# The modulation vectors of the first projection: from TensorE column products to VectorE row sums

### What does this kernel compute?

```python
def modulation(c, c_ctx, w_ada, b_ada):       # w_ada: 1024 x 6144, conditions c and c_ctx: 1024
    m  = silu(c)     @ w_ada + b_ada           # six vectors of 1024: shift, scale, gate (attention), shift, scale, gate (ffn)
    mc = silu(c_ctx) @ w_ada + b_ada           # the same for the context tokens
    ...
u  = (rmsnorm(x)   * (1 + scale) + shift) @ w_in   # 512 x 1024 times 1024 x 2304
uc = (rmsnorm(ctx) * (1 + scale_c) + shift_c) @ w_in
```

### What was edited?

The 16 modulation panels are stored transposed, so that a panel holds 256 output features, 128 on the partitions twice, each with its 1024 weights in a row. Once, before the projection's last chunk of panel 0, TensorE spreads the two condition vectors over all partitions into banks 4 to 7. For each panel VectorE then runs four operations (two blocks of 128 outputs, two conditions): weights times condition, the row's sum into `mod`. The product itself is written where nobody reads it. The biases are added in three operations after the last panel. TensorE's small products, ScalarE's copies of the parts and VectorE's bias per panel go away in this stage. ScalarE now copies the context as well as the tokens.

```diff
+    unread = nc.alloc_sbuf_tensor_at("unread", [P, D], F32, offset=stats + 2 * 4 * TOK)
...
-        def te_ada(name, b):
...
-        def ac_ada(name, b):
...
-        def ve_ada(name):
...
+        def condition(q):
+
+            return PS[:, 4 + 2 * q:6 + 2 * q, :].rearrange("p b n -> p (b n)")
+
+        def te_conditions():
+
+            for q in range(2):
+                for k in range(NC):
+                    to = 4 + 2 * q + k // 4
+                    if k % 4 == 0:
+                        wait_bank(to)
+                        bank(to, V, "wi0", "ada", MOD // 2 - 1)
+                    t = te.transpose(PS[:, to, k % 4 * P:(k % 4 + 1) * P], cv[:, k, q:q + 1].broadcast_to([P, P]), EYE)
+            T.up(t, ("wi0", "conditions"))
+
+        def ve_ada_row_sums(panel):
+
+            m = panel - NC
+            if m == 0:
+                ve.wait_ge(*T[("wi0", "conditions")])
+            ve.wait_ge(*ada_landed[m % 2][("wi0", panel)])
+            rows_of = mix1[0]["ada"][m % 2].rearrange("p k n -> p (k n)")
+            for j in range(2):
+                weights = rows_of[:, j * D:(j + 1) * D]
+                if (panel, j) != (NC, 0):
+                    ve.wait_ge(*V[("wi0", "unread", 2 * panel + j - 1)])
+                for q, to in enumerate((unread[:], weights)):
+                    V.up(ve.scalar_tensor_tensor(to, weights, 1.0, condition(q), ALU.mult, ALU.mult,
+                                                 accum_out=mod[:, 0, 2 * panel + j, q:q + 1]),
+                         ("wi0", "ada", panel) if q else ("wi0", "unread", 2 * panel + j))
+
+        def ve_ada_rows(p, j):
+            if p and j < 2:
+                ve_ada_row_sums(NC + 2 * p + j - 2)
+
+        def ve_ada_biases():
+            ve.wait_ge(*V.now())
+            for at, to in ((2 * NC, SC_F), (SC_F, G_F), (G_F, MOD)):
+                bias = col("b_ada", at, to - at).unsqueeze(2).broadcast_to([P, to - at, 2])
+                V.up(ve.scalar_tensor_tensor(mod[:, 0, at:to, :], mod[:, 0, at:to, :], 1.0 if at == SC_F else 0.0, bias,
+                                             ALU.add, ALU.add))
...
-                back = T[(name, "parts", start + m - 2)] if m >= 2 else slots_used[m] if slots_used else None
+                back = V[(name, "ada", start + m - 2)] if m >= 2 else slots_used[m] if slots_used else None
...
+            if k == 7:
+                te_conditions()
...
-                        te_ada("wi0", b) if l == 0 else None, (2 if l else 1) if at == 0 else 0)
+                        start=(2 if l else 1) if at == 0 else 0)
...
+                    if l == 0:
+                        A.up(ac.activation(b["U"][:, m, SEQ:TOK], PS[:, 2 + j, 0:CTX], ACT.Copy), (name, "c", m))
...
-                ac_gemm(name, to - at, evac, ac_ada("wi0", b) if l == 0 else None)
+                ac_gemm(name, to - at, evac)
...
-                    if ctx:
+                    if ctx and l:
...
-                ve_gemm(name, to - at, evac, ve_ada("wi0") if l == 0 else None)
+                ve_gemm(name, to - at, evac, None if l else ve_ada_rows)
+            if l == 0:
+                ve_ada_biases()
...
-                gp.wait_ge(*T[("wi0", "parts", MOD // 2 - 2)])
+                gp.wait_ge(*V[("wi0", "ada", MOD // 2 - 2)])
...
+def row_panels(w):
+
+    return w.T.reshape(-1, 2, P, D).transpose(0, 2, 1, 3).reshape(-1, P, PANEL)
...
+    ada[NC:MOD // 2] = row_panels(a["w_ada"][0])[NC:MOD // 2]
```

More of the change, by code:

```diff
@@ L1230, in evac @@
                     if ctx:
-                        bank(2 + to, V, name, "c", m)
+                        bank(2 + to, V if l else A, name, "c", m)
                 ready = te_normed(f"wi{l}", True) if at == 0 else (lambda k: None)
@@ L1255, in evac @@
                          (name, "x", m))
+                    if l == 0:
+                        A.up(ac.activation(b["U"][:, m, SEQ:TOK], PS[:, 2 + j, 0:CTX], ACT.Copy), (name, "c", m))
                     if 2 * at + m == UG:
-                        ac.wait_ge(*V[project_key(l, "c", UK)])
+                        ac.wait_ge(*(V if l else A)[project_key(l, "c", UK)])
                         for x in range(2):
                             ac_head_squares(l, x)
-                ac_gemm(name, to - at, evac, ac_ada("wi0", b) if l == 0 else None)
+                ac_gemm(name, to - at, evac)
         def ve_project(l):
@@ L1326, in ve_fold @@
                 if l == 0:
-                    ve.wait_ge(*A[project_key(l, "x", c)])
+                    ve.wait_ge(*A[project_key(l, "c", c)])
             for at, n in ((0, SEQ), (SEQ, CTX))[:2 - l]:
@@ L1612, in gp_tables @@
             if l == 0:
-                gp.wait_ge(*T[("wi0", "parts", MOD // 2 - 2)])
+                gp.wait_ge(*V[("wi0", "ada", MOD // 2 - 2)])
             dft_landed.up(gp.dma_start(b["FX"][:], dft_x), f"fo{l}")
             if l == 0:
-                gp.wait_ge(*T[("wi0", "parts", MOD // 2 - 1)])
+                gp.wait_ge(*V[("wi0", "ada", MOD // 2 - 1)])
                 dft_landed.up(gp.dma_start(b["FC"][:], dft_c), f"fo{l}")
@@ L1713, in te_fourier @@
             for part, c in ("x", UV), ("c", UV):
-                te.wait_ge(*(V if part == "c" else A)[project_key(l, part, c)])
+                te.wait_ge(*(V if l and part == "c" else A)[project_key(l, part, c)])
             turned_values(0)
```

### What does the profiler show before the change?

The page is one execution under the profiler, slowest core; times in us unless marked ns, Lnnn a source line. Parts: engine busy times, 40 slices in busy tenths (PEclk is TensorE's granted clock), DMA queues, the critical chain, the costliest instruction groups (busy, mean ns, idle before and its releaser), DMA issues.

```text
span 3666.6 us, 57676 instructions
## 1 busy us (share of the span) xinstructions
PE 3533.8 (96%) x23578; PEld 3107.7 (85%) x23578; DVE 2335.6 (64%) x3614; ACT 1515.0 (41%) x2466; POOL 244.3 (7%) x256
## 2 busy tenths in 40 slices
PE   7999899999999989999999999899999999999998
PEld 5876788999978667899889997688998899888898
DVE  4135756655671676486668677667676767567767
ACT  3125344433442535254425444534353445234434
POOL 1020400000000230000010003001000000011000
PEclk9999899999999989999999999999999999999999
DMA  6424012222221121232223232122232233322222
GB/s 249 166 89 174 7 48 82 76 75 81 78 101 58 50 87 70 95 104 90 104 95 109 86 131 82 58 79 89 101 125 81 88 102 121 108 77 81 96 99 95
DMA packets 81989, 346.96 MB, mean 95 GB/s; under 512 B 11024, under 2 KB 13200, under 8 KB 50752
## 3 DMA queue, kind: packets, MB, share of 16 engines
q1 hardware_dynamic: 70416, 305.30, 23.9%
q0 software_dynamic: 9008, 35.87, 2.8%
q10 hardware_dynamic: 2304, 2.10, 0.2%
HBM read 337.46 MB, written 2.10 MB: 93 GB/s over the span
## 4 chain that ended last, share of the span: by engine, by line
PE 82%; DVE 9%; ACT 4%; issue 3%; DMA 1%; POOL 1%; SPq 0%; DVEq 0%; ACTq 0%; POOLq 0%
PE PS L2515 26%; PE PS L592 21%; PE PS L625 18%; PE PS L594 4%; DVE WL L569 2%; ACT WH L564 2%; PE PS L1356 2%; PE PS L2367 2%; PE PS L1372 1%; DVE nmax_a L1506 1%; PE PS L1411 1%; PE PS L1983 1%; PE PS L1004 1%; PE PS L934 1%; DMA raw<-in_panels 1%
## 5 line engine op out<-in xcount | busy, mean ns | idle before, releaser
L569 DVE TENSOR_TENSOR WL<-raw,WH 128x2048 fp32r<-128x2048 f32 x176 | 409.1, 2329 | 201.0 <-ACT WH L564 200.8
L564 ACT ACTIVATE WH<-raw 128x2048 fp32r<-128x2048 f32 x176 | 334.9, 1908 | 284.1 <-PE PS L592 157.2
L2680 DVE TENSOR_TENSOR SL<-raw,SH 128x512 fp32r<-128x512 f32 x264 | 180.4, 687 | 53.7 <-ACT SH L2595 44.1
L2515 PE MATMUL PS<-XH_ff,SH 128*128 128x384 f32 (+1 forms) x512 | 159.7, 312 | 0.0
L2515 PE MATMUL PS<-XL_ff,SH 128*128 128x384 f32 (+1 forms) x512 | 159.6, 312 | 0.0
L2515 PE MATMUL PS<-XH_ff,SL 128*128 128x384 f32 (+1 forms) x512 | 159.6, 312 | 0.0
L625 PE MATMUL PS<-XHq,WH 128*128 128x512 f32 (+1 forms) x448 | 157.1, 351 | 2.6 <-DVE XLq L3074 2.6
L625 PE MATMUL PS<-XHq,WL 128*128 128x512 f32 (+1 forms) x448 | 154.0, 344 | 0.0
L625 PE MATMUL PS<-XLq,WH 128*128 128x512 f32 (+1 forms) x448 | 153.9, 343 | 0.0
L2570 ACT ACTIVATE SH<-raw 128x1024 fp32r<-128x1024 f32 x88 | 92.8, 1054 | 113.6 <-PE PS L592 81.1
L2342 DVE SCALAR_TENSOR_TENSOR X<-PS,mod,X 128x512 f32<-128x512 f32 x104 | 63.4, 644 | 107.6 <-PE PS L594 56.6
(11 more groups left out here) (624 smaller groups left out, 11391.1 us busy)
## 6 DMA issues: line engine op xcount, KB each, us to landing
raw<-in_panels SPq DMA_DIRECT2D x202, 1024.0 KB, 4.8
raw<-in_panels SPq DMA_DIRECT2D x248, 256.0 KB, 3.3
ada_win<-in_ada_panels POOLq DMA_DIRECT2D x18, 1024.0 KB, 5.0
ada_at<-in_ada_panels SPq DMA_DIRECT2D x14, 1024.0 KB, 4.8
piece<-in_ada_panels SPq DMA_DIRECT2D x20, 512.0 KB, 6.2
ada_start<-in_ada_panels POOLq DMA_DIRECT2D x6, 1024.0 KB, 17.5
X<-in_xT SPq DMA_DIRECT2D x4, 768.0 KB, 10.7
FX<-in_dft_x POOLq DMA_DIRECT2D x2, 1024.0 KB, 7.0
```

What stands on the lines that cost most here:

```text
L564: H.up(ac.activation(WH[s].rearrange("p k n -> p (k n)"), raw[:, n % 2, :], ACT.Copy), n)
L569: L.up(ve.tensor_tensor(WL[s].rearrange("p k n -> p (k n)"), raw[:, n % 2, :], WH[s].bitcast(F32).rearrange("p k n -> p (k n)"), ALU.subtr ...
L2515: mm = te.matmul(PS[:, banks[f](i), 0:half], w[:, op(up, q), k * P:(k + 1) * P], b[x][t][:, k, :], start=first and k == 0 and r == 0, stop ...
L2680: return ve.tensor_tensor(SL_[:, op(up, q), :], src, SH_[:, op(up, q), :].bitcast(F32), ALU.subtract)
```

### What were the times without the change?

| what | us |
|---|---|
| time, median of 3 runs (3656.69 to 3668.72) | 3667.48 |
| the profiled execution, its own time | 3668.03 |
| its span in the trace | 3666.6 |
| TensorE busy, of the span | 3533.8 |
| VectorE busy, of the span | 2335.6 |
| the stretch 67.3 to 227.5 us (projection panels 1 to 8): length | 160.20 |
| TensorE busy in it | 160.20 |
| VectorE busy in it | 28.64 |
| ScalarE busy in it | 30.61 |

### Did it help?

The kernel now needs 0.63% less time.

The changed kernel took 3642.02 us (median of 4 runs, 3640.18 to 3645.24) against 3667.34 us before (4 runs, 3656.69 to 3668.72): a ratio of 0.9937, 95% interval 0.9924 to 0.995. The prediction was 3641 us. The profiled execution took 3640.18 us with a span of 3638.2 us.

The account below looks back on a forecast made before the run. TensorE was taken to bound the first projection: sixteen halves at 8.32 us, 133 us against 160 us, give 27 us less, against under 1 us for transposes and last evacuation. From 3667.34 us it predicted 3641 us, range 3633 to 3654 us.

Parts of the forecast that it names:

- The sum: 27 us less in the stage: First projection: sixteen halves at 8.32 us are 133 us, against 160 us for the stage, so 27 us less.
- the time of half a panel without small products: First projection, TensorE: 24 products for the tokens and 24 for the context take 8.32 us a half panel.
- The transposes that spread the conditions: 16 transposes, once, where TensorE waits for VectorE anyway; with a slightly longer last evacuation, under 1 us.
- VectorE just keeps up.: First projection: passes of 1.3 us, 10.4 us a panel, with weight split and wait 15 us in a panel of 16.7 us.
- The strongest way to the other side: Row-sum pass at half rate, about 2.5 us: eight panels 195 us, kernel near 3700 us; slower by over 0.3%: chance 0.06.
- The context copies on ScalarE: End of the first projection: ScalarE copies tokens and context in turn, a slightly longer last evacuation; with the transposes under 1 us.
- Little given back later: After the first projection: later stages should not change, so little of the gain should be given back; no size given.

### Why was the prediction right, and which steps were off?

**The main cause.** In this stage TensorE never waited, and between the projection's halves it also multiplied the modulation panels: 1.43 us of small products beside nearly every one of the 16 halves, 22.7 us in all, and 0.1 us more in the first large product after them. The change moved this work to VectorE, and the stage went from 159.86 to 135.75 us, 24.1 us less. With the small products alone put back on TensorE, and all the other engines as changed, the stage took 160.13 us and the kernel 3670.2 us. The median of the whole kernel fell by 25.3 us (3667.34 to 3642.02).

**The sum: 27 us less in the stage.** Right in kind, 24.1 us in size. The mis-sized term is the time of half a panel without small products. The prediction took 8.32 us for it, read in the first half of the trace before. There the products up to the first small one took 8.44 us (69.36 to 77.80), 0.1 us of it in the slower first product. In the next half they took 8.58 us (79.67 to 88.25), and the halves from the second to the fifteenth started 10.01 us apart:

```profile
77.80 0.95 PE L1012 MATMUL PS<-HM,AD_win 128*128 128x2 f32 x8
79.67 0.50 PE L592 MATMUL PS<-XHp,WH 128*128 128x512 f32 x1
88.25 0.50 PE L1012 MATMUL PS<-HM,AD_win 128*128 128x2 f32 x4
```

So the half that was read is the only one of sixteen at the faster of two paces. In the changed kernel's first trace all halves took 8.48 us. In a repeat they did take 8.32 us, and its stage was 133.20 us, 26.7 us less than before.

**The transposes that spread the conditions, put with a longer last evacuation at under 1 us, "in a place where TensorE waits for VectorE anyway".** This step was wrong. TensorE waits 1.58 us for VectorE one chunk earlier, and it does so before and after the change. The transposes stand in a place without a wait and cost all of their 1.67 us, 1.9 us with the change of shape (6.24 us from the end of that wait to panel 1, against 4.36 us before). No run has them one chunk earlier, inside the wait.

**How near the total came is partly luck.** The stage and the transposes together give 22.2 us where the prediction had 26 us. That would be some 3645 us, inside the predicted range too. The measured 3642.0 us holds about 3 us more, from parts of the kernel that the change does not touch and that differ by as much between executions of the same code.

**The gain split by product.** With only the column products (eight in each of 16 halves, 32 x 256) put back, the stage took 154.74 us: they cost 19.0 us, and the two sums in each half (128 x 2) the remaining 5.4 us. About 3 us of the 19.0 are the changes between large and small products.

**"VectorE just keeps up."** The conclusion held, the margin was larger. A pass was put at 1.3 us and took 1.14 us from start to start, 9.1 us a panel instead of 10.4. VectorE was idle for 5.54 us in each panel of 16.96 us, and its last pass ended 2.6 us before the next stage needed the bank. With the sums cut to 16 of 1024 weights, which takes 66 us off VectorE, the stage took the same 135.75 us, so its work there is free. With each pass done twice it no longer is: a panel took 22.06 us and the kernel 3690.7 us.

**The strongest way to the other side, a pass at half rate and a kernel near 3700 us.** It did not happen. A pass over 1024 elements took 1216 ns and the weight split over 2048 elements 2292 ns, so 1024 elements more cost 1076 ns, about 1.05 ns an element, and the pass fits the same rate. The Trainium skill, Vector Engine (DVE) Microarchitecture Reference, "Points that are easy to get wrong", says that this operation's throughput halves with two sources in SBUF that are not bf16, and gives as the reason that both read ports are then taken and none is left for reading the accumulator back. Here the condition lies in PSUM, and the trace shows the full rate. The same operation with both float32 sources in SBUF, but without a row sum, stands elsewhere in the changed kernel (groups of instructions, whole trace):

```profile
L896 DVE SCALAR_TENSOR_TENSOR XL_ff<-X,mod,XH_ff 128x512 fp32r<-128x512 f32 x16 | 12.0, 752 | 0.5
L896 DVE SCALAR_TENSOR_TENSOR XL_ff<-X,mod,XH_ff 128x256 fp32r<-128x256 f32 x8 | 3.8, 479 | 0.0
```

These 256 elements more cost 273 ns, 1.07 ns an element, so without a row sum the measurement shows no halving. No run has both sources in SBUF together with a row sum. The Trainium skill, on the same page under "Measured stream behaviour on trn2", puts one element at 1.0417 ns and one instruction at about 75 ns more, which gives an estimate of 1.14 us for 1024 elements; the trace agrees with 1.14 us. The row's sum costs an instruction of its own (82 or 83 ns, 64 of them), which starts together with the next pass, so that the passes still start 1.14 us apart. That there are two instructions is what the Trainium skill says in VectorE: DVE Perf Modes, "Two Vector instructions with no wait between them"; the trace agrees.

**The context copies on ScalarE.** The prediction gave them no gain and a little loss at the end. With them put back on VectorE the stage took 135.68 us, and 0.3 us behind it was saved. The kernel took 3644.3 us, which can't be told from the changed kernel's 3642.0 us.

**Little given back later.** Right. From the first attention product to the end the traces show 3410.4 us before and 3408.7 us after (256.25 to 3666.6, 229.46 to 3638.2).

### What carries over to other kernels?

Where an engine is busy all the time, look for the small work between its large operations and count it from end to start, change-over included: here 1.53 us a half, of which 1.2 us went with the column products and 0.3 us with the sums. Read such a term in several halves, not in the first alone. A matrix times one or two vectors can go to VectorE as row sums at about 1.1 us for 128 rows of 1024, provided that VectorE has idle time in each period, not only on average. What the new work needs from the busy engine counts in full unless it lies inside a wait: look up which chunk the wait precedes. Check the end of the stage too: work that VectorE does behind TensorE blocks the next stage if it holds a bank. It ended 2.6 us ahead here and 22 us late with the passes doubled.

### What was not expected of the hardware?

**Two paces of the same products.** The same 48 products of a half took 8.32 us throughout the stage in one execution of the changed kernel and 8.48 us throughout in another, with a granted clock of 1.00 in both, 16 x 0.16 = 2.6 us. Both paces also occur inside one execution: the kernel before ran its first half at the faster pace and the other fifteen at the slower one, and with the passes doubled the pace changed several times within the stage. In these traces it changed only where the large products were interrupted, by a wait or by small products, and not at every interruption. VectorE's row sums are not the reason: with the passes cut to 16 elements the pace was 8.48 us, with all passes it was 8.48 or 8.32 us. Nor is it the chip: the run with the column products alone had 8.48 us on the chip on which the repeat had 8.32 us. What sets it stays open.

**A few us that belong to no part of the change.** From the first attention product to the end the code is the same, and the profiled executions took 3405.2 us (row sums cut to 16 weights), 3405.5 us (passes doubled), 3408.4 us (column products put back), 3408.7 and 3408.8 us (the changed kernel, twice), 3410.4 us (before), 3413.9 us (all small products put back) and 3415.4 us (context copies on VectorE). The Fourier stage took 27.6 us in both traces of the changed kernel and 24.3 us with the context copies on VectorE. In these, places where the granted clock drops to 0.5 to 0.9 for some 10 us come and go from one execution to the next: in stretches of 10 us, the clock was at 0.74 and 0.91 from 210 to 230 us in the changed kernel, and at 1.00 with the context copies on VectorE. That fits the Fourier stage: 27.6 us at a mean clock of 0.88 is 24.3 us at 1.00. For the rest the clock alone does not give the order. An estimate from stretches of 10 us (TensorE's busy time times the missing share of the clock) puts its cost at 45 us in the longest of these, but at 39 us in the shortest and 36 us in the one of 3408.4 us. A difference of 5 us between two medians of different sessions can be read only with the stage beside it.
